# Hybrid decoder layer on one core: TensorE signals the release of each weight tile itself, where the DMA queue watched the result counters before

## Chip, cores and metric

One core of a Trainium2 chip. The metric is the device time of one execution in microseconds. The engines are TensorE (PE, with its weight loads as PEld), VectorE (DVE), ScalarE (ACT), GpSimd (POOL), and SyncE (SP), which issues most of the DMA transfers.

## What is computed

One inference step of one layer, for 1024 prompt tokens and 8 x 8 sample tokens, in float32. Cut to what matters here:

```
hn   = rmsnorm(x) * (1 + sc1) + sh1
q, k, v, g_ret, x_lru, g_lru, gate_a, gate_b = split(hn @ w_in)
o    = chunked retention(rope(q), rope(k), v)          # 8 heads
ret  = silu(g_ret) * head_groupnorm(o)
xl   = causal_conv(x_lru)
h    = rg_lru(xl)   # r, i = sigmoid(block-diagonal matmuls of xl), then a scan
lru  = h * gelu(g_lru)
x    = x + g1 * ((sigmoid(gate_a) * ret + sigmoid(gate_b) * lru) @ w_out)
x    = x + g2 * peer(rmsnorm(x) ...)   # 128 experts per token, gathered from two tables
y    = rmsnorm(x)
```

## The kernel before, in words

The program runs in blocks, and each engine's program is written out by hand with semaphores between them: an engine waits with `wait_ge(sem, n)` until a semaphore has reached n, and an instruction raises one by `then_inc`. `sem_inc` raises one by an instruction of its own.

The part that the change touches is the mixing stage. It runs twice over the 8 feature groups `f` (one retention head and 128 channels each): once for half A (`zA`, the first 256 prompt tokens and the 64 sample tokens, 320 columns) and once for half B (`zB`, the other 768 prompt tokens, in two slices of 384 columns). `f` is a hardware loop of 7 rounds (`Fori`), and the last round is written out behind it (`last=True`). In loops the values waited for are computed in registers.

In a round, `mix_tensor` gives TensorE this order: `part(1)` to `part(5)` (L806: 8 matmuls for each slice, with the weight tile `w_part[j-1]`; in float32 each is two instructions in the trace), between them the small retention matmuls (L835 transposes, L842, L850, L887/L889; in half A also L856, L863, L871, L879, L895, L897), two `lru_gate` (L814, weight tile `wab`), then, for the next round, `qkv_high` and `qkv_low` (L777, weight tile `w_qkv`), with the two `mean` (L905) behind each. In half B the ends of the parts are followed thus: part 1 by part 2, part 2 by transposes, part 3 by `kv`, part 4 by `lru_gate(0)`, part 5 by `lru_gate(1)`, this by `qkv_high`, and `qkv_low` by the mean of `dsq`. In half A (one slice): part 2, transposes, transposes, `score`, `kv_s`, `qkv_high`, mean.

Results go to two PSUM areas in turn, `pj` (5 uses a round) and `pk` (4 uses). The last matmul of each use raises `pj_ready` or `pk_ready`; ScalarE reads the area and raises `pj_free` or `pk_free` (L707, L736, L745 and the like).

The weights have one tile each, so those of round f+1 may only be loaded once round f has used them. SyncE does this in `mix_sync`: for each tile in order it waits and issues the load. The wait was `weights_used` or `gates_used`: it worked out which value of `pj_ready` or `pk_ready` stands for the end of the last matmul that reads that tile. In the last round the same waits stand before the loads of `w_out`. Beside the mixing of half B, VectorE also does pieces of the expert search and dot products (`fill`), and GpSimd gathers expert rows.

`Chain` and `hold` (L227, one more `sem_inc`) are only ways of writing waits.

Of the kernel before, what the change touches and what calls it, by code (L numbers as in the profile page):

```python
# [198 lines left out]
def program(nc, I, O, S):  # L199
# [3 lines left out]
    def sem(name):  # L203
        return ctx.enter_context(nc.semaphore(name))
# [7 lines left out]
    def pslice(z, bank, n):  # L212

        return bank[:, n * BANK:n * BANK + z.slices[n][1] - z.slices[n][0]]
# [14 lines left out]
    with ctx:  # L229
# [110 lines left out]
        def w_in_load(sp, f, j):  # L340

            a, b = (0, CW) if j == 0 else (CW + (j - 1) * P, CW + j * P)
            dst = w_qkv if j == 0 else w_part[j - 1]
            src = I["w_in"][bass.ds(f, 1), :, a:b].rearrange("o (k p) n -> p (o k) n", p=P)
            sp.dma_start(dst[:, :, :], src).then_inc(w_in_sems[j], 16)

        def wab_load(sp, f):
            for q in range(2):
                src = I["wax"][bass.ds(f, 1), 64 * q:64 * q + 64].rearrange("o p a e -> p (o a) e")
                sp.dma_start(wab[64 * q:64 * q + 64, :, 64 * q:64 * q + 64], src).then_inc(wab_in, 16)  # L350

        def s0_load(sp, f):
            src = I["state_ret"][:, bass.ds(f, 1)].rearrange("b o k v -> k (b o) v")
            sp.dma_start(S0[:, :, :], src).then_inc(S0_in, 16)

        def slab_load(sp, f):
            src = I["w_ada"][:, bass.ds(f * ADA_W + len(EARLY) * ADA_W, ADA_W)].rearrange("(k p) n -> p k n", p=P)
            sp.dma_start(ada_late[:, :, :], src).then_inc(ada_in[0], 16)
# [232 lines left out]
        def x_load(sp, g):  # L591
            c0, n = XG[g]
            sp.dma_start(x2T[g][:, :, 0:n], I["xT"][:, c0:c0 + n].rearrange("(k p) t -> p k t", p=P)).then_inc(x_in[g % 2], 16)

        def mg_load(sp, g, heads):
            n = XG[g][1]
            src = S["mga"] if g == 0 else S["mgb"][:, :, (g - 1) * GT:g * GT]
            sp.dma_start(hn2T[g][:, 0:heads, 0:n], src[0:heads].rearrange("f p t -> p f t")).then_inc(mg_in[g % 2], 16)

        def wo_load(sp, j):  # L600

            ks = slice(0, 2) if j == 0 else slice(j + 1, j + 2)
            sp.dma_start(wo[:, ks, :], I["w_out"].rearrange("(k p) n -> p k n", p=P)[:, ks, :]).then_inc(wo_in if j < 6 else ada_in[0], 16)
# [24 lines left out]
                mm.then_inc(o2_ready, 1)  # L628

        pj_ready, pk_ready, pj_free, pk_free = sem("pj_ready"), sem("pk_ready"), sem("pj_free"), sem("pk_free")  # L630
        st_ready, st_free, var_free = sem("st_ready"), sem("st_free"), sem("var_free")
        qkv_ready, xr_ready, xr_used = sem("qkv_ready"), sem("xr_ready"), sem("xr_used")
        rope_ready, glru_ready, gret_ready, ga_ready, ga_used, gb_ready = (sem(n) for n in ("rope_ready", "glru_ready", "gret_ready", "ga_ready", "ga_used", "gb_ready"))
# [1 line left out]
        qkT_ready, pT_ready, kz_ready, S_ready, Sout_ready, o_ready, d_ready, dsq_ready, sdv_ready = (sem(n) for n in ("qkT_ready", "pT_ready", "kz_ready", "S_ready", "Sout_ready", "o_ready", "d_ready", "dsq_ready", "sdv_ready"))  # L635
        mg_ready, mg_out, st_out, lo_out, f_done, slab_row = (sem(n) for n in ("mg_ready", "mg_out", "st_out", "lo_out", "f_done", "slab_row"))

        def weights_used(sp, z, f, j):

            if j % 2 == 0 and j:  # L640
                sp.wait_ge(pk_ready, f * 4 + (4 * z.base + j // 2 + 1))
            elif j == 5:
                sp.wait_ge(pk_ready, f * 4 + (4 * z.base + 4))
            else:
                sp.wait_ge(pj_ready, f * 5 + (5 * z.base + (j + 3) // 2))

        def gates_used(sp, z, f):
            sp.wait_ge(pj_ready, f * 5 + (5 * z.base + 5))

        def mix_sync(sp, z, f, last):  # L650

            b = z.base
            if last:
                for j in range(5):
                    weights_used(sp, z, f, j)
                    wo_load(sp, j)
            if not last:
                for j in range(6):
                    weights_used(sp, z, f, j)
                    w_in_load(sp, f + 1, j)  # L660
                gates_used(sp, z, f)
                wab_load(sp, f + 1)
                if z.sample:
                    sp.wait_ge(slab_row, f + 1)
                    slab_load(sp, f + 1)
            sp.wait_ge(S_ready, f + (b + 1))
            dst = (S["st"] if z.sample else O["ret_prompt"])[bass.ds(f, 1)].rearrange("o k v -> k (o v)")
            sp.dma_start(dst, z.Sall[:, z.nt, :]).then_inc(st_out, 16)
            if z.sample:
                sp.wait_ge(Sout_ready, f * 2 + 2)  # L670
                sp.dma_start(O["ret_sample"][:, bass.ds(f, 1)].rearrange("b o k v -> k (b o) v"), Sout[:, :, :]).then_inc(st_out, 16)
            if not last:
                sp.wait_ge(S0_used, f + (b + 1))
                if z.sample:
                    s0_load(sp, f + 1)
                else:
                    carry_load(sp, f + 1)
            else:
                g = 0 if z.sample else 1
                weights_used(sp, z, f, 5)  # L680
                wo_load(sp, 5)
                sp.wait_ge(mg_out, 16 * (b + H))
                mg_load(sp, g, H - 1)
                gates_used(sp, z, f)
                wo_load(sp, 6)
                x_load(sp, g)
            sp.wait_ge(mg_ready, f + (b + 1))
            sp.dma_start(S["mga" if z.sample else "mgb"][bass.ds(f, 1)].rearrange("o p t -> p (o t)"), z.osb[:, :]).then_inc(mg_out, 16)

        def carry_load(sp, f):  # L690
            sp.dma_start(zB.Sall[:, 0, :], S["st"][bass.ds(f, 1)].rearrange("o k v -> k (o v)")).then_inc(S0_in, 16)
# [79 lines left out]
        def qkv_tiles(pe, z, bank, tiles, free, ready):  # L771

            pe.wait_ge(*free)
            for t in range(*tiles):
                dst = bank[:, (t - tiles[0]) * CW:(t - tiles[0] + 1) * CW]
                for k in range(KC):
                    mm = pe.matmul(dst, z.hnT[:, k, t * P:(t + 1) * P], w_qkv[:, k, :], start=(k == 0), stop=(k == KC - 1))  # L777
            mm.then_inc(ready, 1)

        def qkv_high(pe, z, f):  # L780
            pe.wait_ge(w_in_sems[0], f * 16 + (16 * z.base + 16))
            qkv_tiles(pe, z, pk, z.high, (pk_free, f * 4 + (4 * z.base + 1)), pk_ready)

        def qkv_low(pe, z, f):
            qkv_tiles(pe, z, pj, z.low, (pj_free, f * 5 + (5 * z.base + 1)), pj_ready)

        def mix_tensor(pe, z, f, last):

            b = z.base
            use = {"pj": 1, "pk": 1}  # L790

            def bank_wait(bank):
                n = 5 if bank == "pj" else 4
                pe.wait_ge(pj_free if bank == "pj" else pk_free, f * n + (n * b + use[bank] + 1))
                use[bank] += 1

            def part(j, bank, s):

                if s >= len(z.slices):
                    return  # L800
                if s == 0:
                    pe.wait_ge(w_in_sems[j], f * 16 + (16 * b + 16))
                    bank_wait(bank)
                lo, hi = z.slices[s]
                for k in range(KC):
                    mm = pe.matmul(pslice(z, pj if bank == "pj" else pk, s), w_part[j - 1][:, k, :], z.hnT[:, k, lo:hi], start=(k == 0), stop=(k == KC - 1))  # L806
                if s == len(z.slices) - 1:
                    ready, n = (pj_ready, 5) if bank == "pj" else (pk_ready, 4)
                    mm.then_inc(ready, 1)

            def lru_gate(g):
                bank_wait("pj")
                for n, (lo, hi) in enumerate(z.slices):
                    mm = pe.matmul(pslice(z, pj, n), wab[:, g, :], z.xl[:, lo:hi], start=True, stop=True)  # L814
                mm.then_inc(pj_ready, 1)
# [76 lines left out]
            def outp_s():  # L892
                r = stage_wait()
                pe.wait_ge(S0_in, f * 16 + 16)
                pe.matmul(r[:, 0:TS], z.tok[0:TS, z.nt, P:2 * P], z.pTs[:, :], start=True, stop=False)  # L895
                for q in range(NB):
                    mm = pe.matmul(r[:, q * NS:(q + 1) * NS], S0[:, q, :], z.qxi[:, FIRST + q * NS:FIRST + (q + 1) * NS], start=False, stop=(q == NB - 1))  # L897
                mm.then_inc(st_ready, 1)
# [47 lines left out]
            if z.sample:  # L946
                outp_s()
            lru_gate(1)
            if not last:
                qkv_high(pe, z, f + 1)  # L950
            for s in range(len(z.slices)):
# [310 lines left out]
        with nc.Block() as block:  # L1262
            @block.sync
            def _(sp):
# [45 lines left out]
                with sp.Fori(0, H - 1) as f:  # L1310
                    mix_sync(sp, zB, f, False)
# [943 lines left out]
```

## Time and profile before

| | |
|---|---|
| three runs | 3887.32, 3887.58, 3888.63 us |
| profiled execution: its own time, its span | 3887.58 us, 3885.5 us |
| TensorE matmul busy, share of the span | 3655.6 us, 94% |
| mixing of half A, of half B | about 75 to 480 us, about 637 to 1355 us of the span |
| mean granted TensorE clock | 0.976 of full speed |

Times in the rows are microseconds from the start of the span unless marked ns. "busy" of TensorE is modelled: neighbouring matmuls overlap in the record, so the pitch from start to start is what a matmul costs, and its duration is longer than that. In an idle time, the name behind the arrow is what ended it. "q" behind an engine's name is its sequencer.

### The profile page before, as it was taken

To read this page: it belongs to the slowest core of one execution; us is meant where nothing else is said; L and a number is where in the kernel's file an instruction comes from. 1 tells how busy PE (TensorE), PEld (TensorE's weight loads), DVE (VectorE), ACT (ScalarE), POOL (GpSimd) and SP (SyncE) were. 2 spreads that over 40 slices of the span, in tenths; PEclk is the share of its full clock that TensorE was granted. 3 is DMA by queue.
4 is the path that set the end of the run, shared out by engine and by line. 5 is a ranking of instruction groups with operands and counts; after the bars stand their busy time and mean duration, and the time that the engine had idled before them with its cause. 6 is when DMAs were issued, how large, how long until landed. Compare 5 with 4: busy or idle time off the path is not lost.

```text
span 3885.5 us, 65293 instructions
## 1 busy us (share of the span) xinstructions
PE 3655.6 (94%) x21008; PEld 2906.4 (75%) x21008; DVE 2718.4 (70%) x6129; ACT 1567.2 (40%) x3697; POOL 1653.8 (43%) x1252
## 2 busy tenths in 40 slices
PE   8999989999999998789899999999999998999999
PEld 4666676666666687777787778887788887788887
DVE  3333337777766686898999999999988888683000
ACT  3222211221121213775555555555555555455300
POOL 0000003333433342547676666676767776471000
PEclk9999999999999999999999999999999999999999
DMA  7434344665566686779999999999999999995444
GB/s 243 122 119 135 116 134 158 189 192 181 196 214 195 213 307 236 267 269 372 369 395 361 357 371 383 369 391 388 354 386 380 409 405 354 366 390 190 137 150 153
DMA packets 416087, 1060.12 MB, mean 273 GB/s; under 512 B 39872, under 2 KB 171328, under 8 KB 415936
## 3 DMA queue, kind: packets, MB, share of 16 engines
q0 software_dynamic: 168000, 610.87, 42.6%
q1 hardware_dynamic: 242880, 437.10, 31.9%
q10 hardware_dynamic: 5056, 10.49, 0.7%
q8 instruction: 52, 0.85, 0.1%
q14 instruction: 99, 0.81, 0.1%
HBM read 1031.70 MB, written 26.62 MB: 272 GB/s over the span
## 4 chain that ended last, share of the span: by engine, by line
PE 42%; DVE 18%; DMA 13%; issue 10%; POOL 2%; PEld 1%; ACT 1%; ACTq 0%; DVEq 0%; PEldq 0%; POOLq 0%; SPq 0%
PE vacc L2070 17%; DMA rows<-in_peer_u,eidx 12%; PE vacc L806 10%; DVE rows L1564 7%; PE vacc L777 4%; PE scat L2004 3%; DVE oh1w L1632 2%; POOL rows L1378 2%; DMA vbuf<-in_peer_v 1%; PE scat L2057 1%; PEld vacc L2070 1%; DVE eidf L1462 1%; DVE oh L1627 1%; DVE hot L1552 1%; PE vacc L614 1%
## 5 line engine op out<-in xcount | busy, mean ns | idle before, releaser
L1378 POOL DMA_INDIRECT rows<-in_peer_u,eidx x1088 | 1417.6, 1303 | 1170.5 <-DVE dots L1564 779.7
L2070 PE MATMUL vacc<-W,vbuf 128*128 (+1 forms) x8128 | 1886.8, 387 | 25.5 <-DMA vbuf<-in_peer_v 16.6
L2070 PEld LDWEIGHTS vacc<-W,vbuf 128*128 128x128 f32 x8128 | 1525.6, 192 | 221.2 <-issue 24.7
L1564 DVE CUSTOM_DVE_ANT_0 rows<-rows,htok 128x1024 f32<-128x1024 f32 x1088 | 1348.1, 1261 | 118.1 <-DMA rows<-in_peer_u,eidx 110.3
L1829 ACT ACTIVATE oh<-iota,e2s 128x128 bf16<-128x128 f32 x2048 | 648.5, 390 | 16.4 <-DVE wpart L1603 14.6
L1836 ACT ACTIVATE W<-scat 128x256 f32 x448 | 172.1, 384 | 810.7 <-PE scat L2057 809.1
L806 PE MATMUL vacc<-W 128*128 128x384 f32 x1280 | 430.1, 492 | 1.2 <-ACTq L707 1.2
L1632 DVE TENSOR_TENSOR oh1w<-oh,wpart 128x768 bf16<-128x768 bf16 x512 | 311.1, 608 | 145.9 <-PE scat L2057 125.6
L1370 POOL TENSOR_TENSOR hot<-hot,cid 128x864 f32<-128x864 f32 x68 | 130.0, 1915 | 615.5 <-DVE hot L1552 614.2
L1832 ACT ACTIVATE oh<-oh,ones 128x512 bf16<-128x512 bf16 x512 | 369.6, 722 | 16.7
L806 PEld LDWEIGHTS vacc<-W 128*128 128x128 f32 x1280 | 240.0, 191 | 165.5 <-issue 4.7
L2057 PEld LDWEIGHTS scat<-oh1w,oh 128*128 128x128 bf16 x5376 | 218.0, 97 | 125.9 <-issue 66.6
L2057 PE MATMUL scat<-oh1w,oh 128*128 128x64 bf16 x5376 | 234.0, 192 | 49.0 <-DVE oh1w L1632 45.8
L2004 PE MATMUL scat<-W 128*128 128x256 f32 (+1 forms) x1024 | 252.4, 402 | 7.6 <-DVE W L1447 5.4
L2004 PEld LDWEIGHTS scat<-W 128*128 128x128 f32 x1024 | 196.3, 196 | 47.6 <-issue 7.1
L806 PE MATMUL vacc<-rows,W 128*128 128x320 f32 x640 | 180.0, 436 | 2.5 <-ACTq L707 2.5
L221 ACT ACTIVATE W<-vacc 128x768 f32<-128x768 f32 x32 | 26.0, 811 | 360.6 <-PE vacc L806 360.6
L777 PE MATMUL vacc<-W 128*128 128x256 f32 x768 | 169.8, 381 | 0.0
L777 PEld LDWEIGHTS vacc<-W 128*128 128x128 f32 x768 | 147.0, 192 | 23.3 <-ACTq L745 1.9
L806 PEld LDWEIGHTS vacc<-rows,W 128*128 128x128 f32 x640 | 119.0, 190 | 53.6 <-ACTq L707 5.7
L1378 POOL DMA_INDIRECT rows<-in_peer_v,eidx x64 | 89.5, 1398 | 42.4 <-DVE htok L1573 22.0
L777 PE MATMUL vacc<-W,rows 128*128 128x256 f32 x384 | 96.2, 413 | 4.0 <-ACTq L1156 4.0
(305 smaller groups left out, 2870.1 us busy)
## 6 DMA issues: line engine op xcount, KB each, us to landing
vbuf<-in_peer_v SPq DMA_DIRECT2D x512, 512.0 KB, 6.7
W<-in_w_in SPq DMA_DIRECT2D x80, 512.0 KB, 5.8
W<-in_wq SPq DMA_DIRECT2D x64, 512.0 KB, 4.5
vbuf<-in_w_ada SPq DMA_DIRECT2D x9, 2048.0 KB, 8.1
rows<-in_peer_u,eidx POOLq DMA_INDIRECT x1088, 7.7
W<-in_w_in SPq DMA_DIRECT2D x16, 1024.0 KB, 5.6
W<-in_w_ada SPq DMA_DIRECT2D x3, 2048.0 KB, 15.8
W<-in_w_out SPq DMA_DIRECT2D x12, 512.0 KB, 5.9
```

Of the source, the lines that this page charges most:

```text
L777: mm = pe.matmul(dst, z.hnT[:, k, t * P:(t + 1) * P], w_qkv[:, k, :], start=(k == 0), stop=(k == KC - 1))
L806: mm = pe.matmul(pslice(z, pj if bank == "pj" else pk, s), w_part[j - 1][:, k, :], z.hnT[:, k, lo:hi], start=(k == 0), stop=(k == KC - 1))
L1370: g.tensor_tensor(hot[:, t, :, :], hot[:, t, :, :], bc(cid[:, t, :], 1, [P, TOPK, NCAND]), ALU.mult).then_inc(hot_ready, 1)
L1378: g.indirect_dma_start(rows[:, s, :], None, table[:, :], bass.IndirectOffsetOnAxis(ap=eidx[:, (t // 2) % 2, t % 2, col:col + 1], axis=0)). ...
L1564: v.tensor_tensor_reduce(rows[:, s, :], rows[:, s, :], htok[:, t % 2, :], 1.0, 0.0, ALU.mult, ALU.add, dots[t % 3][:, c:c + 1]).then_inc(u ...
L1632: v.tensor_tensor(oh1w[:, h, :, :, :, :], bc(oh1[:, j % EB, :, :, :], 1, shp), bc(wpart[:, u * QB + j, :, :, :], 3, shp), ALU.mult).then_i ...
L1829: ins = act.activation(oh2[:, h, n, :], iota[:, :], ACT.Abs, bias=e2s[:, bass.ds(k, 1)], scale=-1.0)
L1832: act.activation(oh2[:, h, :, :], oh2[:, h, :, :], ACT.Relu, bias=ones[:, 0:1], scale=-1.0).then_inc(oh2_ready, 1)
L1836: act.activation(W[:, half * HK:(half + 1) * HK, bass.ds(i * (VB * SB) + (u * P + q * SB), SB)], banks[q % 2][:, 0:SB * HK].rearrange("p ( ...
L2004: mm = pe.matmul(scat[u][:, 0:n], wq[j % 4][:, k, :], hn2T[g][:, k, 0:n], start=(k == 0), stop=(k == KC - 1))
L2057: mm = pe.matmul(banks[h][:, n * HK:(n + 1) * HK], oh2[:, h, n, :], oh1w[:, h, j, n // 2, :, n % 2], start=(j == 0), stop=(j == 2), skip_g ...
L2070: mm = pe.matmul(vacc[:, k, :], vbuf[:, s, k * P:(k + 1) * P], W[:, e1, :].rearrange("p o t -> p (o t)"), start=(clear and s == 0 and k % ...
```

## The change

Seven new semaphores: `w_used[0]` to `w_used[5]` and `wab_used`. TensorE waits, behind the last matmul that reads a weight tile, until that matmul's own counter (`pj_ready` or `pk_ready`) has been raised, and then raises the tile's semaphore. SyncE waits for that semaphore, with the plain value f + b + 1. The two helpers that worked out the values are gone.

```diff
+        w_used = [sem(f"w_used{j}") for j in range(6)]
+        wab_used = sem("wab_used")
...
-        def weights_used(sp, z, f, j):
-
-            if j % 2 == 0 and j:
-                sp.wait_ge(pk_ready, f * 4 + (4 * z.base + j // 2 + 1))
-            elif j == 5:
-                sp.wait_ge(pk_ready, f * 4 + (4 * z.base + 4))
-            else:
-                sp.wait_ge(pj_ready, f * 5 + (5 * z.base + (j + 3) // 2))
-
-        def gates_used(sp, z, f):
-            sp.wait_ge(pj_ready, f * 5 + (5 * z.base + 5))
-
         def mix_sync(sp, z, f, last):
...
                 for j in range(5):
-                    weights_used(sp, z, f, j)
+                    sp.wait_ge(w_used[j], f + (b + 1))
                     wo_load(sp, j)
             if not last:
                 for j in range(6):
-                    weights_used(sp, z, f, j)
+                    sp.wait_ge(w_used[j], f + (b + 1))
                     w_in_load(sp, f + 1, j)
-                gates_used(sp, z, f)
+                sp.wait_ge(wab_used, f + (b + 1))
                 wab_load(sp, f + 1)
...
-                weights_used(sp, z, f, 5)
+                sp.wait_ge(w_used[5], f + (b + 1))
                 wo_load(sp, 5)
...
-                gates_used(sp, z, f)
+                sp.wait_ge(wab_used, f + (b + 1))
                 wo_load(sp, 6)
...
         def qkv_low(pe, z, f):
             qkv_tiles(pe, z, pj, z.low, (pj_free, f * 5 + (5 * z.base + 1)), pj_ready)
+            pe.wait_ge(pj_ready, f * 5 + (5 * z.base + 1))
+            pe.sem_inc(w_used[0], 1)
...
                     ready, n = (pj_ready, 5) if bank == "pj" else (pk_ready, 4)
                     mm.then_inc(ready, 1)
+                    pe.wait_ge(ready, f * n + (n * b + use[bank]))
+                    pe.sem_inc(w_used[j], 1)
...
             lru_gate(1)
+            pe.wait_ge(pj_ready, f * 5 + (5 * b + 5))
+            pe.sem_inc(wab_used, 1)
```

## Rows read from the trace of the kernel before

**Rows 1.** Busy time by stage: engines, granted clock, DMA share and GB/s.

```profile
75.00:480.00 405.00, 395.77 (x1628) 263.83 (x1628) 146.40 (x374) 104.40 (x174) 0.00 (x0) 0.97 0.40 121
637.00:1355.00 718.00, 707.07 (x2654) 472.11 (x2653) 514.85 (x943) 146.53 (x168) 252.04 (x210) 0.99 0.61 194
```

**Rows 2.** What TensorE waited for, mixing A: us, times, longest.

```profile
PE scat L871 <- DVEq L1058: 3.9, 7, 0.6
PE vacc L806 <- ACTq L707: 2.5, 8, 1.1
PE scat L842 <- DVE W L1012: 2.3, 8, 0.3
```

**Rows 3.** The same for the mixing of half B.

```profile
PE scat L835 <- issue: 9.5, 3, 6.7
PE vacc L806 <- ACTq L707: 1.2, 1, 1.2
```

**Rows 4.** TensorE's timeline in one round of half B.

```profile
1112.78 1.45 PE L905 MATMUL scat<-sqb,W 128*128 128x384 f32 x4
1114.10 15.75 PE L806 MATMUL vacc<-W 128*128 128x384 f32 x48
...
1136.15 5.33 PE L806 MATMUL vacc<-W 128*128 128x384 f32 x16
1141.41 1.09 PE L842 MATMUL scat<-W 128*64 128x128 f32 x8
1142.43 5.43 PE L806 MATMUL vacc<-W 128*128 128x384 f32 x16
...
1200.62 1.45 PE L905 MATMUL scat<-sqb,W 128*128 128x384 f32 x4
```

**Rows 5.** Costliest TensorE groups, same round: busy us, mean ns, idle before.

```profile
L806 PE MATMUL vacc<-W 128*128 128x384 f32 x162 | 54.2, 489 | 0.0
L777 PE MATMUL vacc<-W 128*128 128x256 f32 x96 | 21.0, 379 | 0.0
```

**Rows 6.** L460, where TensorE already waits for its own matmul.

```profile
L460 PEldq EVENT_SEMAPHORE  x2: 51/51/51, 16.2 to 42.2; - x2
```

**Rows 7.** TensorE's timeline around the first place of L460.

```profile
14.77 0.81 PE L457 MATMUL vacc<-hot,ones 128*128 128x320 f32 x2
15.41 0.70 PE L457 MATMUL vacc<-x,ones 128*128 128x320 f32 x2
16.26 3.16 PE L469 MATMUL scat<-W,cid 128*9 128x512 f32 x7
```

**Rows 8.** The second place.

```profile
40.70 0.81 PE L457 MATMUL nps<-x,ones 128*128 128x384 f32 x2
41.34 0.81 PE L457 MATMUL tps<-x,ones 128*128 128x384 f32 x2
42.46 4.02 PE L469 MATMUL scat<-W,cid 128*9 128x512 f32 x9 [0.30 <-PE tps L457]
```

**Rows 9.** TensorE sequencer's register work at the bank waits, ns min/median/max.

```profile
L794 PEldq ALU_OP  x70: 32/32/32, 80.5 to 1259.9; - x70
L794 PEldq FUSED_REGOPS  x28: 37/37/42, 71.2 to 1206.6; - x28
```

**Rows 10.** TensorE's timeline at the end of a round of half A.

```profile
278.15 7.07 PE L777 MATMUL vacc<-W,rows 128*128 128x256 f32 x32
285.06 0.70 PE L905 MATMUL scat<-W 128*128 128x320 f32 x2
285.96 7.26 PE L806 MATMUL vacc<-rows,W 128*128 128x320 f32 x26 [0.19 <-ACTq L707]
```

**Rows 11.** The chain that ended last, from the end of half B.

```profile
1347.88 5.37 PE vacc L806 x16
1353.64 8.52 DMA W<-scratch_mgb
1362.26 13.32 PE vacc L614 x48
```

**Rows 12.** Busy time and granted clock of short stretches of half A.

```profile
166.00:173.00 7.00, 7.00 (x23) 5.69 (x23) 0.95 (x3) 3.68 (x7) 0.00 (x0) 0.52 0.24 54
217.00:221.00 4.00, 4.00 (x33) 3.68 (x32) 1.57 (x3) 0.44 (x1) 0.00 (x0) 0.99 0.46 131
221.00:224.30 3.30, 3.30 (x9) 2.52 (x9) 0.23 (x1) 1.34 (x3) 0.00 (x0) 0.50 0.02 4
322.00:325.00 3.00, 3.00 (x23) 2.80 (x24) 1.17 (x4) 0.44 (x1) 0.00 (x0) 1.00 0.52 155
```

**Rows 13.** Weight loads of SyncE, count and time to landing.

```profile
L345 SPq DMA_DIRECT2D W<-in_w_in x96: 372/373/5171, 24.1 to 1265.5; - x96
DMA to landing us min/median/max: 3.8/5.7/17.2
```

## The prediction

> **What bounds the kernel now.** I began with the busy time by stage. TensorE is busy for 98% of both mixing stages, 395.8 of 405 us in half A and 707.1 of 718 us in half B [rows 1]; VectorE has 36% and 72% there, and ScalarE less. The waits say the same: in half A some 9 us are lost to other engines [rows 2], in half B about 11 us [rows 3]. A round of half B takes 87.8 us (mean of `dsq` at 1112.78 and again at 1200.62, [rows 4]), and TensorE has no idle time in it at its two large groups [rows 5]. So in the mixing what TensorE adds is added to the stage. Everything later (the search, the gathers, the last matmuls) follows in the programs' order behind it, so I carry the stage's delay to the end undiminished.
>
> **What a matmul costs when it has company.** A 384-column matmul instruction is recorded with 486 to 489 ns [rows 5], but 16 of them take 5.33 us [rows 4], a pitch of (5.33 - 0.486)/15 = 0.323 us. Its last 0.163 us lie under the next one. The 320-column ones (432 ns) and the 256-column ones (379 ns) have the same tail, 0.163 us (from L777 in [rows 10], (7.07 - 0.379)/31 = 0.216 us pitch).
>
> **The change, part by part.**
>
> *SyncE.* It waits as often as before, for the same moments, with a simpler value. The 96 issues of weight loads land after 5.7 us, 17.2 at worst [rows 13], and each tile is wanted again a round later, over 50 us in half A and 88 in half B, so a later issue of some tenths costs nothing. If that cover were gone a load would cost its landing. One place has no cover: in the last round of half B the load of `mgb` is issued right behind the wait for part 5 and TensorE waits for it [rows 11]; there the signal's detour is paid, about 0.1 us.
>
> *TensorE, the price of one wait.* Now TensorE's sequencer stands still behind 7 matmuls of a round until they are complete. Queued behind it is all further TensorE work, which before had been handed over early. The kernel already has this form once, at L460: one instruction that waits for the preceding matmul's counter and raises another [rows 6]. At its first place the last two matmuls begin at 15.41, the next would be due at 15.41 + 2 x 0.268 = 15.95 and begins at 16.26: 0.31 us lost [rows 7], of which 0.16 are the tail and 0.15 the restart. At the second it is due at 41.34 + 2 x 0.323 = 41.99 and begins at 42.46, 0.47 us lost [rows 8]; a further wait (L467) stands between there. Both restarts load only 9 columns of weights. A full tile costs 0.10 us more at a restart: the part that starts behind a pause takes 5.43 us, the one without a pause 5.33 [rows 4]. So a wait costs 0.31 + 0.10 = 0.41 us, plus what sequencer instructions follow it before the next weight load, since these no longer run ahead. For each of these the bounds are 0.04 us (its recorded 32 to 37 ns, [rows 9]) and 0.16 us (0.47 - 0.31). I take 0.10, the middle, as the register work is short but has to be fetched too.
>
> *By place, half B, net of pauses that exist already.* From the code I count the instructions that follow (register work for the value, a separate wait).
> - part 1 to part 2: one, 0.51 us. TensorE then waits 9.5 us in three places for VectorE's rope, in two of them for microseconds [rows 3], which hides it there: 6 times, 3.1 us.
> - part 2 to transposes: two, with half a tile of weights, 0.56 us; 8 times, less 0.4 us that one round waits anyway: 4.1 us.
> - part 3 to `kv`: two, 0.56 us, less 0.16 us that this change of shape costs now (start at 1141.41 where 1136.15 + 16 x 0.323 makes 1141.32, and a slower restart, [rows 4]): 0.40 x 8 = 3.2 us.
> - part 4 to `lru_gate(0)`: three, 0.71 x 8 = 5.7 us.
> - part 5 to `lru_gate(1)`: one, 0.51 x 7, and 0.1 in the last round, 3.7 us.
> - `lru_gate(1)` to `qkv_high`: two, 0.61 x 7 = 4.3 us; the last round's lies in the DMA wait of [rows 11].
> - `qkv_low` to the mean: two, 0.61 us. Behind that mean part 1 waits for ScalarE to have read `pj` (L707), which starts at the same time as before, so 0.14 us of it are waited already (start 1114.10 where 1112.78 + 4 x 0.323 makes 1114.07, and the slow restart, [rows 4]): 0.47 x 7 = 3.3 us. The one ahead of the loop is hidden by a ScalarE copy [rows 3].
>
> Half B: 27.4 us.
>
> *Half A.* Parts 1 to 3 cost 0.51, 0.56 and 0.56 us. Parts 4 and 5 are followed by shape changes that pause now: 0.40 each. That is 2.43 x 8 = 19.4 us. The gate's wait is 0.61 x 7 = 4.3 us. `qkv_low` costs 0.61, less the pause before part 1 that is there now: part 1 begins at 285.96 where 285.06 + 2 x 0.27 makes 285.60, with a slow restart 0.46 us [rows 10]. That leaves 0.15 x 7 = 1.1 us. The waits at L871 and L842 [rows 2] hide nothing, since VectorE's answer there starts from TensorE work behind the new waits. Half A: 24.8 us.
>
> *The clock.* In half A the granted clock falls to 0.50 to 0.52, the lower of the two levels (1.2 GHz), for 3.3 to 7 us at the end of some rounds but not of others (322 to 325 stays at 1.00) [rows 12]. What stands before a fall is the run of small matmuls of L863 to L897 (217 to 221). A short fall costs half its length, 1.7 us, a long one 3.4. New pauses stand before and behind this run. I take one further fall of about 2.9 us; the bounds are one less (-3) and one in each of the three rounds that have none, and one more (+12).
>
> *Sum:* 27.4 + 24.8 + 2.9 = 55 us. The profiled execution took 3887.58 us, 2.1 over its span, and is the median of the three. Forecast: 3887.6 + 55 = 3943 us.
>
> **A rule weighed against the rows.** The traces lose 0.31 us at least per wait [rows 7]. The Trainium skill ("TensorE: Matmul & The Clock Gate", Step-by-step: what each phase is for) has the array's drain overlap the next matmul's fill, so that only a lone matmul shows its drain; by this alone a wait would lose just the drain, and the sum would be that of the first rival below. The trace disagrees on the size: half of the 0.31 us is restart.
>
> **Rivals.**
>
> *Only the tail is lost.* If the restart at L460 is special to the start of a group there, and TensorE picks up at once, each of about 105 exposed waits costs 0.163 us: 17 us, 3905 us. Against it: [rows 7, 8] show the restart at both places.
>
> *No slower.* The counter is raised before the array is empty, and what the sequencer has handed over fills the pause, so a wait is free; or the build drops a wait that an in-order engine always meets, and the change is none on TensorE. Then 3887.6 us, within 2 us. It decides if a wait costs under 0.07 us (7.8 us over 105). For it: matmuls complete in order, so the wait is redundant. Against it: L460 is the same form, and stands in the trace as an instruction that starts after the matmul's end [rows 6 to 8].
>
> *The clock swings.* With a pause every 5 us the lower level is granted in most rounds. If three rounds of half A and six of half B each get a long fall on top, 9 x 3.4 = 31 us, and the sum is 83 us: 3971 us. For it: falls in half A come right behind a run of small matmuls [rows 12]. Against: full clock (1.00) through rounds of half A that already have pauses of 0.3 and 0.6 us [rows 2, 12]. The Trainium skill names this one ("TensorE: Matmul & The Clock Gate", A second HAM failure mode: psum-queue depth-cycling): frequent short idles between groups of matmuls can make the clock swing. No row here shows short pauses alone doing it.
>
> *Half B's delay is absorbed later.* If gathers that run beside half B get ahead in the longer stage, only half A's 25 to 28 us reach the end: about 3914 us. Against: the dot products stand at fixed slots of VectorE's program inside the rounds, and the gathers wait for those.
>
> **How the numbers follow.** Chances: forecast 0.73, only the tail 0.07, no slower 0.05, clock swings 0.11, absorbed 0.04. The forecast's own range: all sequencer instructions (about 190) at 0.04 us and no further fall give 55 - 12 - 3 = 40 us, all at 0.16 us and four falls give 55 + 11 + 9 = 75 us: 3928 to 3963. To leave out no more than 2 in 10 I widen it to 3914 (absorbed) and 3967. A measurement of this kernel can tell about 0.2%, 7.8 us, from no change. Faster by more than that 0.02 (several falls fewer with free waits), within it 0.05, slower 0.93.
>
> **What would show it.** In the profile after: semaphore instructions of TensorE's sequencer behind L777, L806 and L814, seven in a round; pauses of 0.3 to 0.6 us before the next matmul, mostly put down to "issue" or to TensorE itself; an ordinary round of half B of about 91.6 us (the terms of one round above make 3.8) instead of 87.8; half A some 25 to 28 us longer in all; SyncE's loads as quick as before; after the mixing no difference but a shift. I am wrong if the pauses are under 0.2 us, if the rounds lengthen but the end does not, or if the clock's row in the mixing falls below 0.95.

## The result, and the profile after

The changed kernel takes 3952.89 us (median of four runs, 3946.05 to 3959.17); the kernel before took 3888.11 us beside it (3887.32 to 3894.17). The ratio is 1.0160 (1.0146 to 1.0173), slower by some 62 us. All 31 runs of the changed kernel on record lie between 3943.20 and 3959.17, with a median of 3951.85. The profiled execution took 3945.52 us, with a span of 3943.4. Against the profiled execution of before that is 57.9 us more, where the sum made 55.

The busy time by stage (same columns as [rows 1]) shows where it went. TensorE's clock is 0.96 in half A, where it was 0.97. The windows are 23 and 24 us longer, but their bounds are rounded. The first projection of each round (L777 before, L767 after) is a sharper mark. The seven rounds of half A's loop take 395.7 us where they took 369.0; from there to the first projection of half B it is 211.0 us for 206.9, which holds half A's last round; and from that to the last group of `w_out` matmuls (L621) it is 777.5 us for 753.1.

```profile
75.00:503.00 428.00, 401.08 (x1599) 257.38 (x1598) 145.08 (x371) 105.43 (x174) 0.00 (x0) 0.96 0.38 115
668.00:1410.00 742.00, 714.72 (x2648) 467.77 (x2648) 515.21 (x943) 147.08 (x167) 251.72 (x210) 0.99 0.59 187
```

The next rows are what TensorE waited for in half A (us in total, times, longest). Before, VectorE and ScalarE made the entries [rows 2], and VectorE's two are still here (L865, L836). Now TensorE mostly waits for its own matmuls (L798 are the parts, L767 the projections, L808 the gates, L829 the transposes, L836 `kv`, L844 `score`, L857 `kv_s`, L899 the mean):

```profile
PE scat L829 <- PE vacc L798: 5.7, 16, 0.5
PE scat L865 <- DVEq L1054: 3.9, 7, 0.6
PE scat L844 <- PE vacc L798: 3.1, 8, 0.4
PE scat L899 <- PE vacc L767: 2.8, 7, 0.4
PE scat L857 <- PE vacc L798: 2.8, 7, 0.4
PE vacc L767 <- PE vacc L808: 2.7, 7, 0.4
PE vacc L798 <- PE vacc L798: 2.3, 8, 0.3
PE scat L836 <- DVE W L1008: 2.1, 8, 0.3
PE vacc L798 <- ACTq L697: 1.0, 1, 1.0
```

The pause before part 1 (L707 in [rows 2], 2.5 us) is down to the one ahead of the loop (L697), as the new pause covers it. The same for half B (to [rows 3]):

```profile
PE scat L829 <- issue: 6.8, 2, 5.9
PE vacc L808 <- PE vacc L798: 5.0, 15, 0.4
PE scat L836 <- PE vacc L798: 3.1, 8, 0.4
PE scat L899 <- PE vacc L767: 2.9, 7, 0.4
PE vacc L767 <- PE vacc L808: 2.8, 7, 0.4
PE scat L829 <- PE vacc L798: 2.7, 7, 0.4
```

Such an entry holds only the time after the recorded end of the matmul. The lost tail (0.163 us, by which a matmul overlaps the next in the record) and the slow restart come on top. An ordinary round of half B on TensorE's timeline (to [rows 4] and [rows 5]):

```profile
1136.94 7.17 PE L767 MATMUL vacc<-W 128*128 128x256 f32 x32 [0.39 <-PE vacc L808]
...
1159.64 1.53 PE L899 MATMUL scat<-sqb,W 128*128 128x384 f32 x4 [0.43 <-PE vacc L767]
1161.01 10.48 PE L798 MATMUL vacc<-W 128*128 128x384 f32 x32
1171.78 5.42 PE L798 MATMUL vacc<-W 128*128 128x384 f32 x16 [0.29 <-PE vacc L798]
...
1183.42 0.82 PE L829 MATMUL scat<-ident,W 128*64 128x128 f32 x6 [0.40 <-PE vacc L798]
...
1196.17 0.62 PE L836 MATMUL scat<-W 128*64 128x128 f32 x4 [0.40 <-PE vacc L798]
...
1209.62 1.55 PE L808 MATMUL vacc<-W 128*128 128x384 f32 x4 [0.38 <-PE vacc L798]
...
1226.78 1.55 PE L808 MATMUL vacc<-W 128*128 128x384 f32 x4 [0.29 <-PE vacc L798]
1228.72 2.64 PE L767 MATMUL vacc<-W 128*128 128x256 f32 x11 [0.39 <-PE vacc L808]
```

There are seven pauses, and from L767 to L767 it is 91.78 us, where it was 87.84. Between part 1 and part 2 the last matmul should be followed after 0.323 us and is followed after 1171.78 - (1161.01 + 31 x 0.323) = 0.76 us; with the slow restart (5.42 for 5.33) 0.53 us are lost. The instruction that waits and signals is in the trace 80 times behind the parts (L803), and 16 times each behind `qkv_low` (L777) and the second gate (L944). Its 51 ns do not contain the wait:

```profile
L803 PEldq EVENT_SEMAPHORE  x80: 51/51/51, 80.9 to 1409.8; - x80
...
L777 PEldq EVENT_SEMAPHORE  x16: 51/51/51, 75.3 to 1342.8; - x16
...
L944 PEldq EVENT_SEMAPHORE  x16: 51/51/51, 118.1 to 1411.5; - x16
```

The last group of `w_out` matmuls, which ends the mixing (L621 in both), begins at

```profile
1445.88 3.62 PE L621 MATMUL vacc<-W 128*128 128x256 f32 x16
```

and before it began at

```profile
1390.52 3.62 PE L621 MATMUL vacc<-W 128*128 128x256 f32 x16
```

So 55.4 of the 57.9 us have arisen by then, and the 2500 us behind add 2.5.

### The profile page after: what moved, and what is told of

Same layout as the page of the kernel before. It is cut to its first block, busy times and chain, and to the rows that moved or that the text cites. A ratio compares the mean times of both kernels' runs of the same rounds, so it can differ in the third digit from the quotient of the medians.

```text
span 3943.4 us, 65314 instructions
## 1 busy us (share of the span) xinstructions
PE 3683.0 (93%) x21008; PEld 2904.9 (74%) x21008; DVE 2717.8 (69%) x6129; ACT 1569.6 (40%) x3697; POOL 1628.7 (41%) x1252
## 4 chain that ended last, share of the span: by engine, by line
PE 45%; DVE 17%; DMA 11%; issue 10%; POOL 2%; PEld 1%; ACT 1%; ACTq 0%; DVEq 0%; PEldq 0%; POOLq 0%; SPq 0%
PE vacc L2066 20%; PE vacc L798 10%; DMA rows<-in_peer_u,eidx 9%; DVE rows L1560 7%; PE vacc L767 4%; PE scat L2000 3%; DVE oh1w L1628 2%; POOL rows L1374 2%; PE scat L2053 2%; DMA vbuf<-in_peer_v 1%; PEld vacc L2066 1%; DVE eidf L1458 1%; DVE oh L1623 1%; DVE hot L1548 1%; PE vacc L614 1%
## 5 line engine op out<-in xcount | busy, mean ns | idle before, releaser
L1374 POOL DMA_INDIRECT rows<-in_peer_u,eidx x1088 | 1397.8, 1285 | 1216.1 <-DVE dots L1560 824.1
L798 PE MATMUL vacc<-W 128*128 128x384 f32 x1280 | 431.0, 491 | 3.5 <-PE vacc L798 2.4
L798 PEld LDWEIGHTS vacc<-W 128*128 128x128 f32 x1280 | 239.7, 191 | 168.8 <-issue 10.7
L798 PE MATMUL vacc<-rows,W 128*128 128x320 f32 x640 | 181.9, 437 | 3.4 <-PE vacc L798 2.3
L221 ACT ACTIVATE W<-vacc 128x768 f32<-128x768 f32 x32 | 26.0, 811 | 369.8 <-PE vacc L798 369.8
L767 PE MATMUL vacc<-W 128*128 128x256 f32 x768 | 170.5, 382 | 2.8 <-PE vacc L808 2.8
L767 PEld LDWEIGHTS vacc<-W 128*128 128x128 f32 x768 | 146.5, 192 | 28.5 <-issue 7.0
L798 PEld LDWEIGHTS vacc<-rows,W 128*128 128x128 f32 x640 | 118.4, 190 | 55.8 <-issue 7.7
L767 PE MATMUL vacc<-W,rows 128*128 128x256 f32 x384 | 101.0, 427 | 6.7 <-ACTq L1152 4.0
```

The costliest lines, as they stand in the source:

```text
L1374: g.indirect_dma_start(rows[:, s, :], None, table[:, :], bass.IndirectOffsetOnAxis(ap=eidx[:, (t // 2) % 2, t % 2, col:col + 1], axis=0)). ...
```

## The experiments

The differences are between medians, against the kernel before run beside them on the same chip: 3891.07 us for e1 to e4 (19 runs), 3890.81 for e5 to e8 (17), 3890.50 for e9 and e10 (12). The ratio with its interval is the firmer figure where the two differ (e5: 38.2 us by the medians, 34 by the ratio, 27 to 41). Each kernel has one profiled execution.

| run | what | us | difference | ratio (95%) |
|---|---|---|---|---|
| e1_pe_only | TensorE's side alone | 3948.61 | +57.5 | 1.0147 (1.0133 to 1.0162) |
| e2_act_signal | ScalarE signals, before its copy | 3901.58 | +10.5 | 1.0025 (1.0014 to 1.0036) |
| e3_deferred | TensorE's waits a group later | 3895.29 | +4.2 | 1.0009 (1.0000 to 1.0018) |
| e4_two_more | two more instructions behind each | 3977.11 | +86.0 | 1.0225 (1.0212 to 1.0239) |
| e5_half_a | waits in half A only | 3929.04 | +38.2 | 1.0088 (1.0069 to 1.0106) |
| e6_half_b | waits in half B only | 3913.80 | +23.0 | 1.0063 (1.0046 to 1.0080) |
| e7_act_late | ScalarE signals, behind its copy | 3889.55 | -1.3 | 0.9996 (0.9985 to 1.0007) |
| e8_a_quiet | two waits of half A a group later | 3935.48 | +44.7 | 1.0115 (1.0094 to 1.0136) |
| e9_two_waits | these two waits alone | 3904.05 | +13.6 | 1.0037 (1.0024 to 1.0050) |
| e10_split_run | order of half A, no new wait | 3908.01 | +17.5 | 1.0046 (1.0030 to 1.0061) |

### Whose side costs: e1_pe_only

```diff
# against the changed kernel: SyncE's waits as before
-                    sp.wait_ge(w_used[j], f + (b + 1))
+                    weights_used(sp, z, f, j)
...
-                sp.wait_ge(wab_used, f + (b + 1))
+                gates_used(sp, z, f)
```

> TensorE waits for its own matmuls and raises the seven new semaphores as in the changed kernel, but SyncE watches the old counters again (nobody reads the new ones). My theory, that all the cost is TensorE's pauses: as slow as the changed kernel, 58 to 65 us over the kernel before, 3946 to 3953 us; pauses of the same size in its profile. Rival, that the later or slower release of SyncE's loads costs: well below that, under 3930 us.

It is 57.5 us over the kernel before, and its ratio lies at the lower end of the changed kernel's interval, well inside the noise of both. Its ordinary rounds of half B take 91.8 us, as the changed kernel's do. TensorE's side is the cost; SyncE's is worth nothing that can be told.

### The signal without TensorE: e2_act_signal and e7_act_late

```diff
# e2, against the kernel before, with SyncE as changed; likewise at the other six waits
             act.wait_ge(pk_ready, f * 4 + (4 * b + 3))
+            act.sem_inc(w_used[4], 1)
             evac(z, z.gate, pk, ACT.Sigmoid).then_inc(ga_ready, 1)
# e7 instead
             act.wait_ge(ga_ready, f + (b + 1))
             act.sem_inc(pk_free, 1)
+            act.sem_inc(w_used[4], 1)
```

> The seven semaphores and SyncE's plain waits on them stay, but ScalarE raises them, behind waits on the same counters that it makes anyway; TensorE waits for nothing new. My theory: within 0.2% of the kernel before, 3884 to 3892 us. Rival (SyncE's side costs, or separate semaphores do): above 3900 us.

> As the run in which ScalarE raises the seven semaphores, but each signal stands behind ScalarE's copy of the result, beside its existing signal that the bank is free, and no longer between the wait and the copy. My theory for that run's extra 10 us, that the signal in front of the copy holds the load of the next function table back until the matmuls are done: here the rounds of half B are 87.85 us again and the time is within 0.2% of the kernel before. Rival, that ScalarE's signals cost by their number: rounds stay at 89.2 us and the time some 10 us over the kernel before.

e2 came out 10.5 us over, above the rival's bound of 3900 us, but for neither of the reasons the rival names: e7 has the same semaphores and the same waits of SyncE, and is at no difference. ScalarE's timeline in e2, half B, shows why (L221 is the helper that all these copies go through):

```profile
1137.98 1.28 ACT L221 ACT_TABLE_LOAD   x1 [9.90 <-PE vacc L803]
1139.28 0.81 ACT L221 ACTIVATE W<-vacc 128x768 f32<-128x768 f32 x1
```

and the same place in the kernel before:

```profile
1126.02 1.28 ACT L221 ACT_TABLE_LOAD   x1 [0.23 <-ACT scr L221]
1135.70 0.81 ACT L221 ACTIVATE W<-vacc 128x768 f32<-128x768 f32 x1 [8.39 <-PE vacc L806]
```

An `ACT_TABLE_LOAD` brings in the table of the next function (sigmoid, gelu and so on). Before, it starts at once, and only the copy waits for the matmuls. With the signal in front, the signal carries the wait, and the table load stands behind it. Each copy that needs a new table comes 1.28 us later. A round of half B takes 89.23 us, 1.38 more, as TensorE waits for the bank before part 5:

```profile
PE vacc L803 <- ACTq L731: 8.2, 8, 1.1
```

The Trainium skill ("ScalarE: Activation LUTs", What ACT_TABLE_LOAD costs) gives 1283 ns for the load, as here, and a drain of 1380 ns on top; here no drain shows on either side, as the activation starts 0.02 us after the load's end (1137.98 + 1.28 to 1139.28) and the load of the kernel before 0.23 us after the copy ahead of it. In e7, with the signal behind the copy, the load is early again (1142.97, 0.24 us after the copy before it, where its own copy comes at 1154.11), the rounds are 87.85 us, and the time is that of the kernel before: the second expectation held.

```profile
1142.97 1.28 ACT L221 ACT_TABLE_LOAD   x1 [0.24 <-ACT W L221]
1154.11 0.81 ACT L221 ACTIVATE W<-vacc 128x768 f32<-128x768 f32 x1 [9.86 <-PE vacc L803]
```

### Is it the wait or the empty queue: e3_deferred

```diff
# against the changed kernel; the waits leave part(), lru_gate's place and qkv_low
             part(1, "pj", 0)
+            release(0)
             part(1, "pj", 1)
             part(2, "pk", 0)
+            release(1)
...
                 part(3, "pj", 0)
+                release(2)
...
                 part(4, "pk", 0)
+                release(3)
...
             part(5, "pk", 0)
+            release(4)
...
                 qkv_high(pe, z, f + 1)
+                release(5)
+                release(6)
```

`release(j)` is the wait for the counter of tile j's last matmul, and the raising of its semaphore.

> TensorE makes all seven waits and signals of the changed kernel, but each one matmul group later (the wait for part 1 behind the first 8 matmuls of part 2, and so on; in the last round the last two stay). The wait then comes up in the sequencer while 16 matmul instructions of the next group are queued. My theory, that a wait costs only because the queue runs empty behind it: most of the cost is gone, 3887 to 3900 us. Rival, that waiting instructions cost by themselves: 105 times 0.1 to 0.16 us, 3898 to 3905 us; second rival, that any wait of TensorE for its own counter empties the array wherever it stands: as the changed kernel, above 3940 us.

The difference is 4.2 us (by the ratio 0 to 7). All seven waits are made, and the pauses are gone. These rows are from a round of half B in e3 (87.85 us from L767 to L767), at places where the changed kernel pauses; L796 are the parts and L810 the gates:

```profile
1112.56 15.75 PE L796 MATMUL vacc<-W 128*128 128x384 f32 x48
...
1159.17 1.45 PE L810 MATMUL vacc<-W 128*128 128x384 f32 x4
...
1175.78 1.45 PE L810 MATMUL vacc<-W 128*128 128x384 f32 x4
1177.07 3.18 PE L767 MATMUL vacc<-W 128*128 128x256 f32 x14
```

Parts 1 and 2 are one stretch of 48 again, and both gates follow without a pause. A wait costs what the queue behind it lacks; with 16 queued matmul instructions it costs nothing. Both rivals fall: from the first projection of half B to L621 e3 takes 753.1 us, as the kernel before does. The end of the mixing is no later than before in the profiled execution (L621 at 1388.85, where it was 1390.52), so the 4.2 us, if they are there, do not come from the waits but from the part behind, whose time varies (see below).

### What each further instruction costs: e4_two_more

```diff
             pe.sem_inc(w_used[j], 1)
+            hold(pe)
+            hold(pe)
# and behind the other two signals
```

> The changed kernel with two more semaphore instructions of TensorE without a wait behind each of the seven new signals. My theory, that each sequencer instruction between the release and the next weight load adds its own time, since nothing runs ahead then: 210 x 0.10 to 0.16 us = 21 to 34 us over the changed kernel, about 3968 to 3985 us. Rival, that they overlap the restart of the array: within 5 us of the changed kernel.

The run is 28.5 us over e1, or 0.14 us for each of 210 added instructions. The pause before `qkv_high` is 0.73 us where it was 0.39:

```profile
1158.18 7.17 PE L767 MATMUL vacc<-W 128*128 128x256 f32 x32 [0.73 <-PE vacc L812]
...
1252.07 6.30 PE L767 MATMUL vacc<-W 128*128 128x256 f32 x28 [0.70 <-PE vacc L812]
```

The round is 93.89 us (91.78 + 14 x 0.151). My theory held; the price is near its upper end. The whole shows a little less than 0.15 us each, and in half A's loop the clock was low for less time in e4's profile than in e1's (23.8 against 37.4 us).

### Where it arises, and whether it lasts: e5_half_a and e6_half_b

```diff
# in the changed kernel, around each wait and signal of TensorE (e5; e6: if not z.sample)
+            if z.sample:
                 pe.wait_ge(pj_ready, f * 5 + (5 * b + 5))
                 pe.sem_inc(wab_used, 1)
# SyncE watches the old counters in the other half
```

> The seven waits and signals in half A only; half B as before the change. My theory: 24.8 us of pauses by the terms of the prediction, 26 us by the pauses measured in the changed kernel, and 3 to 6 us from the clock, so 28 to 32 us over the kernel before, all of it standing ahead of half B. Rival, that the two halves are not additive (a delay in A is absorbed in the stage between or in B): under 20 us.

> The seven waits and signals in half B only. My theory: 24 to 28 us over the kernel before, rounds of 91.8 us instead of 87.8, the whole of it still there at the end. Rival, that gathers running beside half B get ahead in the longer stage and the delay is absorbed behind it: a stage 25 us longer, but an end under 15 us later.

The medians give 38.2 and 23.0 us, the ratios 34 (27 to 41) and 25 (18 to 31): together 59 to 61, where the whole is 57.5 to 62, so they add up. With these intervals neither half can be told from the bounds that I had set. The profiled execution of e5 does lie above them: it is 37.2 us longer from the first projection of half A to that of half B. The clock fell in all seven rounds of its loop, for 40.8 us in all, where the kernel before has 23.8. Half B's delay stays to the end, against the rival: in e6 the last group of `w_out` matmuls begins at 1415.99, 25.5 us later, and the span is 25.3 us longer. Two successive rounds of e6 begin 91.81 us apart (L785 are the projections):

```profile
1106.60 1.77 PE L785 MATMUL vacc<-W 128*128 128x256 f32 x7 [0.39 <-PE vacc L828]
...
1198.41 1.77 PE L785 MATMUL vacc<-W 128*128 128x256 f32 x7 [0.39 <-PE vacc L828]
```

### The clock in half A: e8_a_quiet, e9_two_waits, e10_split_run

In the changed kernel the lower clock comes in each of the seven rounds of half A's loop, for 3.4 to 6.8 us each. Three of the stretches (columns as in [rows 12], the granted clock is the third figure from the right):

```profile
173.00:177.00 4.00, 3.62 (x11) 2.29 (x11) 0.22 (x1) 2.23 (x3) 0.00 (x0) 0.57 0.05 11
228.00:234.50 6.50, 6.12 (x18) 4.54 (x18) 0.61 (x2) 3.35 (x6) 0.00 (x0) 0.50 0.16 22
286.00:292.50 6.50, 6.12 (x14) 4.25 (x14) 1.12 (x3) 4.80 (x7) 0.00 (x0) 0.50 0.38 96
```

The kernel before had five falls in these rounds, for 3.4 to 6.8 us each, and two rounds with none, as here at 1.00:

```profile
272.00:278.00 6.00, 6.00 (x35) 5.33 (x35) 0.92 (x4) 3.74 (x7) 0.00 (x0) 1.00 0.33 76
```

```diff
# e8, against the changed kernel (half A, not in the last round)
+            # the waits behind part 5 and behind lru_gate(1) now stand here
                 qkv_high(pe, z, f + 1)
+                pe.wait_ge(pk_ready, f * 4 + (4 * b + 4))
+                pe.sem_inc(w_used[5], 1)
+                pe.wait_ge(pj_ready, f * 5 + (5 * b + 5))
+                pe.sem_inc(wab_used, 1)
# e9, against the kernel before: only these two waits, at their places in the changed kernel
# e10, against the kernel before, half A
                 kv_s(4)
                 outp(z.quads[0])
+                part(5, "pk", 0)     # moved from ahead of kv_s(4)
                 outp_s()
```

> The changed kernel, but in half A the two waits that stand before and behind the run of small matmuls (behind part 5 and behind the second gate) come one matmul group later, behind qkv_high, where they hardly pause. The pauses alone give 7 x (0.44 + 0.65) = 7.6 us less than the changed kernel. My theory, that these two also brought the lower clock into every round of half A: some rounds stay at full clock again, and another 3 to 6 us are saved, so 10 to 14 us under the changed kernel, 3936 to 3940 us. Rival, that the pauses all over the round, or the order alone, set the clock: a fall in every round still, 6 to 8 us saved.

> The kernel before with only two of the seven waits, and only in half A: behind part 5 and behind the second gate, before and behind the run of small matmuls. Pauses alone: 8 x 0.44 + 7 x 0.65 = 8 us. If these two are what brings the lower clock into every round of half A: a fall in all seven rounds, no round under 54 us, and 11 to 16 us over the kernel before. If it is the pauses all over the round: some rounds stay at 52 us (50.8 + 1.1) without a fall, and the time is about 8 us over the kernel before.

> The kernel before, with no new wait, but in half A part 5 is put in the middle of the run of small matmuls (behind the retention output of the prompt tokens, ahead of that of the sample tokens). If the run of small matmuls brings the falls of the clock: fewer falls in half A than the kernel before has, rounds near 50.8 us, 5 to 11 us faster (3880 to 3886 us). If not: rounds of 51 to 54 us as before, within 0.2% of the kernel before.

e8 saves 13 us against e1, the amount of my theory, but not by its means: the clock still falls in every round, as the rival said, though mostly for the short stretch (27.2 us in all, where the changed kernel has 34.0). Nor is the amount firm: the intervals (37 to 53 us over the kernel before, against 52 to 63) leave room for the rival's 6 to 8, and between the profiled executions of e8 and the changed kernel half A accounts for 8.6 us. Two of the seven rounds of e8:

```profile
229.20:232.60 3.40, 3.40 (x10) 2.68 (x9) 0.00 (x0) 2.87 (x5) 0.00 (x0) 0.50 0.71 180
283.80:287.20 3.40, 3.40 (x9) 2.63 (x8) 0.00 (x0) 2.37 (x3) 0.00 (x0) 0.50 0.62 171
```

e9, with these two waits alone, has the long stretch in six of seven rounds:

```profile
169.40:176.20 6.80, 6.42 (x17) 4.66 (x17) 1.12 (x3) 4.26 (x7) 0.00 (x0) 0.50 0.28 51
224.00:230.80 6.80, 6.37 (x19) 4.70 (x19) 0.90 (x3) 3.62 (x7) 0.00 (x0) 0.50 0.19 37
```

All seven rounds have a fall, as the first case said; one of them took 53.1 us, under the bound of 54. By my estimate its pauses make 8 us, and it costs 13.6. In the profiled execution half A is 17.9 us longer, and the low stretches of the loop add up to 44.2 us where they were 23.8; at half speed that is worth 10 us, the rest of the 17.9. The two waits beside the small matmuls are enough to bring the falls into every round, but by e8 the other five do so too. e10 missed both its cases: with the run of small matmuls cut in two the clock fell at other places, in six of the seven rounds, and VectorE's answer came late for the second `kv_s` (0.8 us at most, 5.2 us over seven rounds). This is one of the places, with `outp` behind it:

```profile
268.83 1.33 PE L863 MATMUL scat<-W 64*64 64x128 f32 x8 [0.75 <-DVEq L1073]
270.09 1.22 PE L887 MATMUL scat<-W 128*128 128x128 f32 x4
```

There the lower clock holds from 269.5 on, in the middle of the run.

Counted over the profiled executions, the picture is this. With added pauses in half A (the changed kernel, e1, e4, e5, e8, e9) the clock falls in seven of the seven rounds of the loop each time, for 24 to 44 us in all. With half A's order as before and no added pauses there (the kernel before, e2, e3, e6, e7) it falls in two to five of the seven, for 10 to 31 us. So the pauses made falls more frequent, but how long they last overlaps between the two groups, and a single pair of profiles carries several us of chance. What decides between a fall and none in half A stays open.

## Why the prediction was right, and where its terms missed

The forecast was 55 us, the profiled executions differ by 57.9, the medians by 64.8 (by the ratio 57 to 67); both lie in the range. The likeliest case is the one that came. That the sum is met to 0.4 us at the end of the mixing (55.4) is luck: it had 3.0 us too much for half B and 3.1 too little for half A.

- *SyncE costs nothing.* Shown by e1, within a noise of some us; the 0.1 us of the signal's detour is too small to be told.
- *A wait costs because nothing runs ahead behind it.* Shown by e3, where the same waits are free, and by e4.
- *The price of one wait.* 0.41 us for the tail, the restart and the slow first matmul held: in the last round of half B the values need no register work, so that only the waiting instruction itself stands behind part 5's last matmul, and the trace has the next matmul begin 0.634 us after that one, instead of 0.322, with 0.10 us of slow restart: 0.41. The instructions behind were under-sized: I took 0.10 us each; the first costs 0.14 to 0.15 (e4: 0.14 to 0.15), and a further one about 0.09. The trace has the next weight load start 0.08 us behind the start of the waiting instruction with none between (1409.79 to 1409.86), 0.24 with one (part 5) and 0.33 with two (parts 2, 3 and 4). At part 4 I had counted three; only two are in the trace (L929, L786), so that place came out under its term. By place in half B, predicted and measured in us: part 1 0.51, 0.55; part 2 0.56, 0.56; part 3 0.40, 0.44; part 4 0.71, 0.65; part 5 0.51, 0.55; second gate 0.61, 0.66; `qkv_low` 0.47, 0.51. The round is 3.93 us longer, and I had 3.77.
- *Half B: 27.4 predicted, 24.4 measured* (from the first L777 at 637.5 to the end of the mixing, and from 668.4). The cover of VectorE's late rope was under-sized: in the round from 902 to 994 us TensorE waited 2.7 us, and the clock fell behind that wait. The changed kernel has 0.9 us of it left and no fall, and the round is only 0.5 us longer instead of 3.9. I had counted only part 1's wait as hidden there.
- *Half A: 24.8 of pauses and 2.9 of clock predicted; from the first L777 of half A to that of half B 30.8 measured.* The measured pauses of a round are about 3.3 us, so some 26 of these are pauses. That leaves about 5 for the clock, where I had one further fall; there were two more in the loop, and the sum of the low stretches in it went from 23.8 to 34.0 us, half of which difference is 5. This term was under-sized, and it is also the least certain one: the low stretches add up to 40.8 us in e5 and to 23.8 in e4.
- *Only the tail is lost* (3905 us), *no slower* and *absorbed later* are refuted by the timeline, by e1 and by e6 (its span is 25.3 us longer).
- *The clock swings.* Half of it came: in every round of half A, with a few us and not 31, and in no ordinary round of half B, whose pauses are as long. The Trainium skill ("TensorE: Matmul & The Clock Gate", A second HAM failure mode: psum-queue depth-cycling) has frequent short idles between groups of matmuls make the clock swing; half A agrees, with falls in seven rounds for five, and half B, with seven pauses in a round and the clock at 1.00, does not.
- *The spread.* The changed kernel's runs lie between 3943 and 3959 us. I had carried the tail behind the mixing as a pure shift. The added waits leave no mark on its length, but it varies: from the first matmul behind L621 to the end of the span it took 2491.5 us before (from 1393.98), 2494.1 in the changed kernel (from 1449.34), 2505.5 in e3 (from 1392.31) and 2488.2 in e7 (from 1400.74), none of which has an edit there; the other kernels lie between these. Why it varies wasn't tried.

## What to carry to other kernels

When an engine waits for its own last instruction only to pass the news on, it pays with its pipeline: tail, restart and each sequencer instruction up to the next weight load, here 0.4 to 0.65 us on a TensorE that is 98% busy. If another queue needs such a signal, let it watch the counter that the instruction raises anyway (the kernel before), or send the signal one group of work later, when the queue is full (e3), or from the engine that reads the result, behind its copy (e7). Before a signal is put between a wait and an activation, look whether a table load hides under that wait.

## What the runs showed of the hardware

TensorE's sequencer runs ahead of the array: in the kernel before, the register work for the transposes that begin at 1135.50 (L825) is done at 1130.1, with 16 matmul instructions still to start. A wait for a matmul that is one group of 16 instructions back costs nothing (e3). A semaphore instruction without a wait still takes 0.14 to 0.15 us of a TensorE whose queue is empty (e4). A ScalarE wait carried by a semaphore instruction holds the next table load back until it is met, so that the load's full 1.28 us come on top (e2); when the activation comes right behind the wait, the load runs ahead of it (kernel before, e7).
